# The value projection of two dilated attention groups as seven products of sums, with strided weight operands

## The diff under test

The stage `at_v` keeps blocks 0 and 1 (group 0). For each dilated group a stage `at_st` multiplies the 512x1024 operand (token halves: residues 0 and 1, residues 2 and 3) by the 1024x1024 weights through seven products of 256 tokens by 512 by 512, instead of eight. The sorted copies of u are gone. Three operands (A11, A12, A22) are read from u itself as stationary operands with a stride of four elements; the four sums are made once by DVE, from hi plus lo, and split again into hi and lo. The weight sums (four for each group) are made by DVE in place, in `yT` and `tmp`, where the quadrants are loaded; ACT and DVE split them as they did the chunks. Each product is added into `at_v` from PSUM by DVE, and three are written by ACT (one of them negated).

```diff
-    add("at_v", 6, KT, "act")
+    add("at_v", 2, KT, "act")
+    for i in range(2):
+        add(f"at_st{i}", 1, KT, None)
...
-                by_residue_hi, by_residue_lo = sb("u_hi_by_residue", [P, KT, S], F32R, sub), sb("u_lo_by_residue", [P, 4, S], F32R, sub)
+                value_sums_hi, value_sums_lo = (sb(n, [P, 3, 4, 256], F32R, sub) for n in ("value_sums_hi", "value_sums_lo"))
...
-        by_residue_lo = [(by_residue_lo if k < 4 else by_residue_in_tmp)[:, k, :] for k in range(KT)]
-        residues = lambda t: t.rearrange("p (c r) -> p r c", r=4)
-        by_four = lambda t: t.rearrange("p (r c) -> p r c", r=4)
+        V11, V12, V22 = yT[:, 0:4, :], yT[:, 4:8, :], tmp[:, 0:4, :]
+        value_weights = {B11: V11, B12_22: V12, B_SUM3: V11, B21: V12, B_SUM4: V12, B11_12: V11, B22: V22}
+        VALUE_PRODUCTS, VALUE_WEIGHTS = (A11, A11_21, A2_SUM, A12, A22, A22_21, A_SUM), (B11, B12_22, B_SUM3, B21, B_SUM4, B11_12, B22)
+        by_residue = lambda t, kh, th: t.rearrange("p k (c r) -> p k r c", r=4)[:, 4 * kh:4 * kh + 4, 2 * th:2 * th + 2, :]
+        two_residues = lambda t: t.rearrange("p k (r c) -> p k r c", r=2)
+        sums_4 = [two_residues(by_residue_in_tmp[:, 4 + 2 * i:6 + 2 * i, :].rearrange("p k (h n) -> p (k h) n", h=2)) for i in range(2)]
+        value_operands = {x: tuple(by_residue(t, kh, th) for t in (u_hi, u_lo)) for x, kh, th in ((A11, 0, 0), (A12, 1, 0), (A22, 1, 1))}
+        value_operands.update({x: tuple(two_residues(t[:, i, :, :]) for t in (value_sums_hi, value_sums_lo)) for i, x in enumerate((A11_21, A2_SUM, A22_21))})
+        value_operands[A_SUM] = tuple(sums_4)
+        VALUE_READY = {A11_21: 1, A2_SUM: 2, A22_21: 3, A_SUM: 4}
+        value_f = [two_residues(at_v[:, j, 2 * D:3 * D].rearrange("p (k c) -> p k c", c=256)) for j in range(TB)]
...
+            def value_quadrant(i, dst, kh, nh, done):
+                w = a["attn_w_in"][0].rearrange("(t p) n -> p t n", p=P)
+                for j in range(2):
+                    k0, n0 = 4 * kh + 2 * j, (i + 1) * 3 * D + 2 * D + 512 * nh
+                    sp.dma_start(dst[:, 2 * j:2 * j + 2, :], w[:, k0:k0 + 2, n0:n0 + 512]).then_inc(done, 16)
+            def value_loads(name):
+                i, c0 = int(name[-1]), plan[name]["c0"]
+                sp.wait_ge(s_lo, c0 + 2)
+                value_quadrant(i, V12, 1, 0, s_quad[1])
+                if i == 0:
+                    sp.wait_ge(s_lo, c0 + 5)
+                    value_quadrant(1, V12, 0, 1, s_quad[1])
+                    sp.wait_ge(s_lo, c0 + 6)
+                    value_quadrant(1, V11, 0, 0, s_quad[0])
+                    sp.wait_ge(s_lo, c0 + 7)
+                    value_quadrant(1, V22, 1, 1, s_v22)
...
+                        if name == "at_v" and (b, s) == (1, 1):
+                            sp.wait_ge(s_u, 6 * KT)
+                            value_quadrant(0, V12, 0, 1, s_quad[1])
+                            value_quadrant(0, V22, 1, 1, s_v22)
+                            value_quadrant(0, V11, 0, 0, s_quad[0])
...
+            def value_products_out(name):
+                g, i = plan[name], int(name[-1])
+                first, second = (slice((i + 1) * D + 512 * nh, (i + 1) * D + 512 * nh + 512) for nh in range(2))
+                for s in range(len(PRODUCTS)):
+                    split(name, 0, s)
+                    if s in (0, 3):
+                        for t in range(2):
+                            act.wait_ge(s_prod, g["prod0"] + 2 * s + t + 1)
+                            if s == 0:
+                                sc.copy(at_v[:, 2 + t, first], G[:, t, :])
+                                ins = sc.activation(at_v[:, t, second], G[:, t, :], ACT.Identity, scale=-1.0)
+                            else:
+                                ins = sc.copy(at_v[:, t, first], G[:, t, :])
+                            ins.then_inc(s_free["act"], 1)
...
-                    def upper_by_residue(b):
-                        if b == 0:
-                            for k in range(KT):
-                                sc.copy(by_four(by_residue_hi[:, k, :]), residues(u_hi[:, k, :])).then_inc(s_res_hi, 1)
-                        if b == 2:
-                            gate_rows_out(2, 3)
-                    linear(name, values, after=upper_by_residue)
+                    def value_sums_upper():
+                        n.take(d2a)
+                        sc.copy(value_operands[A11_21][0], value_f[1]).then_inc(s_res_hi, 1)
+                        n.take(d2a)
+                        for x, j in ((A2_SUM, 0), (A22_21, 3)):
+                            sc.copy(value_operands[x][0], value_f[j]).then_inc(s_res_hi, 1)
+                        n.take(d2a)
+                        sc.copy(value_operands[A_SUM][0], value_f[2]).then_inc(s_res_hi, 1)
+                    linear(name, values, bs=range(1))
+                    split(name, 1, 0)
+                    value_sums_upper()
+                    g = plan[name]
+                    for m in range(4):
+                        if m == 3:
+                            split(name, 1, 1)
+                        evicted(g, 1, m, lambda: sc.copy(at_v[:, m, 512:1024], G[:, m, :]))
+                    gate_rows_out(2, 3)
...
+            def first_value_sum(q):
+                dve.wait_ge(s_quad[1], 64 * q + 32)
+                dve.wait_ge(s_v22, v22_0 + 32 * (q + 1))
+                tt(V12, V12, V22, ALU.add).then_inc(s_wsum, 1)
+            def value_weights_lower(c, q, s):
+                x = VALUE_WEIGHTS[s]
+                if x == B12_22:
+                    if q:
+                        first_value_sum(q)
+                    dve.wait_ge(s_wsum, 4 * q + 1)
+                    dve.wait_ge(s_lo, c)
+                    tt(V11, V11, V12, ALU.add).then_inc(s_wsum, 1)
+                elif x == B_SUM4:
+                    dve.wait_ge(s_lo, c)
+                    tt(V12, V12, V11, ALU.add).then_inc(s_wsum, 1)
+                    dve.wait_ge(s_wsum, 4 * q + 3)
+                    tt(V11, V11, V22, ALU.subtract).then_inc(s_wsum, 1)
+                dve.wait_ge(s_hi, c + 1)
+                tt(w_lo[c % SLOTS][:, :, :], value_weights[x], w_hi[c % SLOTS][:, :, :].bitcast(F32), ALU.subtract).then_inc(s_lo, 1)
+            def value_sums():
+                hi = lambda kh, th: by_residue(u_hi, kh, th).bitcast(F32)
+                lo = lambda kh, th: by_residue(u_lo, kh, th).bitcast(F32)
+                f11_s2, f21_t1, f12_s4, f22_s1 = value_f
+                n.own(s_u)
+                tt(f11_s2, hi(0, 0), lo(0, 0), ALU.add)
+                tt(f21_t1, hi(0, 1), lo(0, 1), ALU.add)
+                link(tt(f22_s1, hi(1, 1), lo(1, 1), ALU.add))
+                link(tt(f22_s1, f22_s1, f21_t1, ALU.subtract))
+                n.give(tt(f21_t1, f11_s2, f21_t1, ALU.subtract), d2a)
+                ins = stt(f11_s2, f22_s1, -1.0, f11_s2, ALU.mult, ALU.subtract)
+                n.give(ins, d2a)
+                n.own(d2a)
+                link(tt(f12_s4, hi(1, 0), lo(1, 0), ALU.add))
+                n.give(stt(f12_s4, f11_s2, -1.0, f12_s4, ALU.mult, ALU.subtract), d2a)
+            def value_sum_lower(x, j):
+                dve.wait_ge(s_res_hi, VALUE_READY[x])
+                tt(value_operands[x][1], value_f[j], value_operands[x][0].bitcast(F32), ALU.subtract).then_inc(s_res_lo, 1)
+            def value_products_added(name):
+                g, i = plan[name], int(name[-1])
+                first, second = (slice((i + 1) * D + 512 * nh, (i + 1) * D + 512 * nh + 512) for nh in range(2))
+                for s in range(len(PRODUCTS)):
+                    split(name, 0, s)
+                    if s in (0, 3):
+                        continue
+                    for t in range(2):
+                        n_added = g["add0"] + 2 * (1, 2, 4, 5, 6).index(s) + t
+                        dve.wait_ge(s_prod, g["prod0"] + 2 * s + t + 1)
+                        if n_added >= 4:
+                            dve.wait_ge(s_add, n_added - 1)
+                        if s == 1:
+                            dve.wait_ge(s_free["act"], g["act0"] + t + 1)
+                            ins = stt(at_v[:, 2 + t, second], G[:, 2 + t, :], -1.0, at_v[:, 2 + t, first], ALU.mult, ALU.subtract)
+                        else:
+                            j, cols, bank, op = {2: (2, first, X[:, t, :], ALU.add), 4: (2, first, G[:, 2 + t, :], ALU.add),
+                                                 5: (2, second, X[:, t, :], ALU.subtract), 6: (0, second, X[:, t, :], ALU.subtract)}[s]
+                            ins = tt(at_v[:, j + t, cols], at_v[:, j + t, cols], bank, op)
+                        ins.then_inc(s_add, 1)
...
-                    def lower_by_residue(b):
-                        if b == 0:
-                            dve.wait_ge(s_tile, plan["at_v"]["t0"] + 4)
-                            for k in range(KT):
```

(149 more changed lines are left out.)

## What the kernel has to compute

```python
DILATED_GROUPS = ((128, 1), (512, 4), (2048, 16))      # 8 heads of 128, 512 tokens, D_MODEL 1024
def dilated_attention_mixer(u, cos, sin, w_in, w_out):
    B, S, _ = u.shape
    proj = (u @ w_in).astype(jnp.float32).reshape(B, S, N_GROUPS, 3, ATT_HEADS, ATT_HEAD_DIM)
    ...
    for gi, (window, dilation) in enumerate(DILATED_GROUPS):
        q = apply_partial_rope(proj[:, :, gi, 0], cos, sin) * scale
        k = apply_partial_rope(proj[:, :, gi, 1], cos, sin)
        v = proj[:, :, gi, 2]
        o_g, lse_g = dilated_group_attention(q, k, v, window, dilation)
        ...
    wts = jax.nn.softmax(jnp.stack(lses, axis=0), axis=0)
    o = jnp.einsum('gbsh,gbshd->bshd', wts, jnp.stack(outs, axis=0))
    return o.reshape(B, S, D_MODEL).astype(u.dtype) @ w_out
```

## Where the time went without the edit

| | |
|---|---|
| time, median of 3 (lowest to highest) | 2894.68 us (2894.61 to 2895.87) |
| profiled execution: its time, its span | 2896.12 us, 2894.3 us |
| PE busy in the span | 2864.8 us (99%) |
| PE weight loads busy | 2366.1 us (82%) |
| DVE busy | 1693.6 us (59%) |
| ACT busy | 1227.6 us (42%) |
| granted PE clock | 0.999 of full |
| chain that ended last | PE 89%, DVE 5%, ACT 3%, DMA 2%, issue 1% |

### One profiled run, no edit

How to read it: one execution, slowest core, us unless ns; L and a number is a source line. 1 busy time by engine, 2 the same in 40 slices (tenths; PEclk the granted TensorE clock), 3 DMA queues, 4 the chain that set the end, 5 groups by cost and what they waited for, 6 DMA issues and landing times.

```text
span 2894.3 us, 38609 instructions
## 1 busy us (share of the span) xinstructions
PE 2864.8 (99%) x16106; PEld 2366.1 (82%) x16106; DVE 1693.6 (59%) x2470; ACT 1227.6 (42%) x1882; POOL 74.0 (3%) x63
## 2 busy tenths in 40 slices
PE   7999999999999999999999999999999999999999
PEld 6878887888887777888888877888888877888887
DVE  6776656645255656533335764666674663656677
ACT  5555422235233333531324465454444455444444
POOL 0000011200000000000000000000000000000000
PEclk9999999999999999999999999999999999999999
DMA  8443355542332222233332222224423222234323
GB/s 303 168 138 117 117 187 184 189 135 91 99 102 65 78 68 77 67 109 95 102 99 84 88 88 74 88 102 131 131 77 106 77 84 73 88 117 131 104 87 115
DMA packets 224637, 320.93 MB, mean 111 GB/s; under 512 B 16496, under 2 KB 123344, under 8 KB 223568
## 3 DMA queue, kind: packets, MB, share of 16 engines
q1 hardware_dynamic: 207504, 266.96, 28.7%
q0 software_dynamic: 11888, 49.29, 5.4%
q10 hardware_dynamic: 5072, 2.23, 0.3%
HBM read 308.98 MB, written 2.11 MB: 107 GB/s over the span
## 4 chain that ended last, share of the span: by engine, by line
PE 89%; DVE 5%; ACT 3%; DMA 2%; issue 1%; ACTq 0%; SPq 0%; DVEq 0%
PE G L2412 46%; PE G L2419 16%; PE G L2471 5%; PE G L2365 4%; PE G L2454 4%; PE X L2365 4%; PE X L2738 1%; PE G L2437 1%; PE X L2516 1%; DMA ada_raw<-in_ada_w 1%; PE X L2752 1%; DVE w_lo L1440 1%; DVE w_lo L1457 1%; DMA raw<-in_w_ff 1%; PE X L2838 1%
## 5 line engine op out<-in xcount | busy, mean ns | idle before, releaser
L2412 PE MATMUL G<-u_hi,w_hi 128*128 128x512 f32 x2096 | 835.0, 398 | 1.9 <-issue 1.9
L2412 PE MATMUL G<-u_hi,w_lo 128*128 128x512 f32 x2096 | 817.6, 390 | 0.0
L2412 PE MATMUL G<-u_lo,w_hi 128*128 128x512 f32 x2096 | 817.0, 390 | 0.0
L1440 DVE TENSOR_TENSOR w_lo<-raw,w_hi 128x2048 fp32r<-128x2048 f32 (+3 forms) x210 | 471.8, 2249 | 437.8 <-ACT w_hi L745 436.7
L745 ACT CAST w_hi<-raw 128x2048 fp32r<-128x2048 f32 (+3 forms) x214 | 401.8, 1878 | 426.1 <-DMA raw<-in_w_ff 148.2
L2412 PEld LDWEIGHTS G<-u_hi,w_hi 128*128 128x128 f32 x2096 | 393.7, 188 | 89.1 <-issue 9.3
L2412 PEld LDWEIGHTS G<-u_hi,w_lo 128*128 128x128 f32 x2096 | 393.5, 188 | 84.1
L2412 PEld LDWEIGHTS G<-u_lo,w_hi 128*128 128x128 f32 x2096 | 394.1, 188 | 78.6 <-issue 1.4
L2252 DVE TENSOR_TENSOR hid_f<-silu_g,G 128x512 f32<-128x512 f32 x44 | 30.1, 688 | 167.2 <-PE G L2412 153.9
L1573 DVE SCALAR_TENSOR_TENSOR acc<-ada_raw,cond,acc 128x512 f32<-128x512 f32 x140 | 105.2, 752 | 13.3 <-DMA ada_raw<-in_ada_w 3.9
L2454 PE MATMUL G<-u_hi,w_hi 128*128 128x256 f32 x384 | 109.3, 285 | 2.8 <-DVE u_lo L1719 2.8
(11 more groups left out here) (512 smaller groups left out, 4726.3 us busy)
## 6 DMA issues: line engine op xcount, KB each, us to landing
raw<-in_ffn_w_in SPq DMA_DIRECT2D x88, 512.0 KB, 4.8
ada_raw<-in_ada_w POOLq DMA_DIRECT2D x40, 1024.0 KB, 5.7
raw<-in_w_ff SPq DMA_DIRECT2D x72, 512.0 KB, 4.5
raw<-in_w_in SPq DMA_DIRECT2D x56, 512.0 KB, 4.0
raw<-in_attn_w_in SPq DMA_DIRECT2D x96, 256.0 KB, 3.7
raw<-in_ffn_w_out SPq DMA_DIRECT2D x40, 512.0 KB, 4.6
raw<-in_hgrn_w_in SPq DMA_DIRECT2D x32, 512.0 KB, 4.8
yT<-in_w_ff SPq DMA_DIRECT2D x28, 512.0 KB, 8.9
```

The source lines that it names most:

```text
L1440: tt(w_lo[slot][:, 0:nk, 0:w], raw[slot][:, 0:nk, 0:w], w_hi[slot][:, 0:nk, 0:w].bitcast(F32), ALU.subtract).then_inc(s_lo, 1)
L2412: ins = mm(G[0:c1_ - c0, m, :], w[iw][:, k, c0:c1_], xs[ix][:, x0(b) + kk, :], start=first, stop=last, skip_group_check=True)
```

## Forecast, written ahead of the run

PE was taken to bound the kernel where the change acts, running without a gap through the value stage. The terms -10.6 + 1 + 1.5 gave -8.1 us, so 2886.6 us, range 2883.8 to 2893.5.

## Timing with the edit

About level: a run takes 0.5% more time than it did.

The changed kernel takes 2909.5 us (2906.35 to 2912.14) against 2894.64 us before: ratio 1.005, 95% interval 1.0033 to 1.0068. It is slower by 14.9 us, where 8 us less were forecast. The profiled execution took 2909.43 us (before: 2896.12 us), 13.3 us more.

A forecast was written before the change was run, and what follows sets the result against it.

The forecast's parts named there:

- The strided loads: Value stage, 144 of 336 matmuls loading stationary operands with a stride of four: mostly hidden, 1 us lost.
- The saving: Value stage on PE: 336 matmuls replace 384, and the 48 that go save 10.6 us at 0.222 us each.
- DVE's term: Two dilated groups: DVE nearly full, 32.1 us of work in PE's 37.3 us per group; PE waits 1.5 us.
- The named way to the other side: Value stage: unhidden strided loads cost 8.9 us, late weight sums 10 us, giving 2903 us; chance of slower 0.08.

## Afterwards

### Why the prediction was wrong

**The main cause, shown.** The change is slower because PE, which had been fed without a gap, now waits 16.6 us in four places for DVE, and loses 5.1 us more to the half clock (1.2 GHz instead of 2.4) behind two of those waits. The strided loads take 1.2 us and 0.5 us is not assigned; the 48 matmuls saved are worth 10.9 us, so 12.5 us are lost in the stage. Most of it is order, not volume: 16.3 us came back by a change of order alone, on DVE and of one load. With the sixth product's addition placed ahead of DVE's next split the kernel took 2898.95 us in place of 2909.5 us; with also the last chunk of group 0 loaded ahead of the quadrants, and the sums of u made ahead of the first weight sum, it took 2893.16 us, which is the time of the kernel before (ratio 0.9994, 0.9985 to 1.0004), not the 8 us less that were forecast.

**The saving, right.** It was put at 48 matmuls at 0.222 us, 10.6 us. The pace is 0.227 us, and the saving 10.9 us. The 0.222 us was read from ACT's evictions, and the first of these ran about 2.6 us late, behind a cast.

**The strided loads, right.** The prediction saw in the trace that loads overlap and took 1 us for 144 of them, by judgement. The kernel before with its 384 residue matmuls reading u with the stride took 3.4 us more, and its trace puts the values' end 3.2 us later: 8 ns a matmul, so 1.2 us for 144. The load itself went from 188 to 310 ns, even more than the 284 ns reckoned from the 32-column loads. The Trainium skill (TensorE: Matmul & The Clock Gate, Back-to-back issue gap) says that the spacing of a stream of loads and matmuls is set by both, pipelined; the trace agrees, with a pace of 235 ns and loads of 310 ns. That the strided loads cause the loss is disproved by the changed kernel with contiguous operands (of the wrong tokens, as many matmuls), 2909.67 us.

**The step that failed: DVE's term, 1.5 us.** This was the price of PE waiting for DVE. It came from a mean load (DVE's 32.1 us of work in PE's 37.3 us for a group) and from an older stage of the same kind, in the second network, that waited 4.2 us in seven groups. Its measured counterpart is 16.6 us of waits, and 5.1 us of half clock with them. Besides 1.8 us before the fifth product of group 1, whose weights are a sum that DVE made late, three things were left out:

- DVE's work before the first product was in no term: the eight operations for the sums of u, 12.7 us, stand in program order ahead of the first quadrant's remainder. In front of them DVE idled 11.73 us, since the last ordinary chunk was loaded behind 3 MB of quadrants. Together: 6.0 us of waiting and 2.5 us of half clock. With the chunk loaded ahead of the quadrants and the sums ahead of the first weight sum this wait fell to 0.19 us, but others opened behind it, and the kernel took 2905.45 us, 4.1 us less.
- The seventh product accumulates in the bank that the sixth had just filled, and on DVE the sixth's addition stood behind a split that hung on a late load. In the older stage the sixth product is in another bank. Together: 8.8 us of waiting (3.0 us in group 1 and 5.8 us in group 2) and 2.6 us of half clock. Turning two steps on DVE gave 10.5 us back.
- No term had the clock. Each of the two waits above 5 us was followed by half clock (granted clock 0.50) while PE already worked again, so it cost almost half as much again. The length of the wait alone doesn't decide: in these runs 2.88 and 2.89 us had no half clock behind them, 1.90, 2.53 and 3.02 us did. The same page of the Trainium skill (TensorE: Matmul & The Clock Gate, What's actually happening) says that an idle array falls to 1.2 GHz and that activity releases it; the clock rows of the changed kernel agree, 0.50 at 726 to 732 us after a wait of 5.84 us, and in the kernel with the addition placed first 1.00 from 808 to 814 us, behind a last product that no longer waited.

**The named way to the other side, half right.** This was the rival that the prediction priced at 2903 us: 8.9 us from strided loads not hidden and 10 us from late weight sums. PE did wait for DVE, and longer, though only 1.8 us of it hung on a late weight sum, and the rest on the sums of u and on an addition; the strided half did not happen.

**What stays open.** With both orders mended the values end at 804.6 us, 3.3 us earlier than before, and the span is 2.3 us shorter, so 1 us is lost later; this was not followed. In the stage, 2.5 us of waiting before the fourth product of group 1, about 2 us of half clock behind it and 1.2 us in three smaller waits are left. Leaving out the sums of u, 12.6 us of DVE's work, didn't remove them (2893.66 us): the fourth product's weights were issued 5.1 us earlier and landed no earlier. They took 13.2 us to land, with 2080 packets of the gate rows under way, and 4.4 us in group 2, without them. Over the runs the landing gets shorter, 13.2, 8.5 and 6.7 us, the later the load is issued behind these packets (2.0, 6.8 and 8.8 us); that they are the cause wasn't tried by moving them.

### What to carry to other kernels

When a change takes work off a saturated engine and gives it to one at 86% of the same time, a mean doesn't show the waits: write down for each product when its operands can be ready, with the other engine's instructions in program order, and look first at the start of the stage, where one-time work piles up. Never let an operation that frees the next accumulator stand behind one that waits for a load. Count a wait of some microseconds on the matmul engine at its length and, where the trace shows a slower clock behind it, at that too: here 2.5 us behind waits of 6 us. When less work on one engine changes nothing, look at what the freed time lets start earlier, and whether that ends earlier.

### What the runs showed of the hardware

- A weight load of 128 columns takes 188 ns contiguous and 310 ns with a stride of four fp32 elements, but such matmuls of 512 columns follow one another at 235 ns instead of 227 ns: consecutive loads overlap.
- DVE adds 1024 strided elements of u in 1.97 us and 1024 contiguous ones in 1.23 us. The Trainium skill (Advanced Engine Details and Errata, SBUF Cachelines) says that full speed needs at least two hits on a line of 16 bytes; a stride of four fp32 elements makes one, and both the DVE and the weight load row agree with a penalty.
- Four executions of the changed kernel spread over 5.8 us (2906.35 to 2912.14). That is not more than the kernel before has in 21 executions, 2892.82 to 2900.09 us. The profiled execution with contiguous operands had a half clock more than that of the changed kernel: the seventh product of group 1 took 7.18 us instead of 5.57 us, behind waits of 3.02 and 2.88 us.
- A load of 512 KB took 13.2 us to land when it was issued 2.0 us behind two transfers of 4 KB in 2080 packets, 6.7 us when issued 8.8 us behind them, and 4.2 to 4.4 us without them.
